# Ten weight pieces of the second layer issued from GpSimd's DMA queue

**Profile.** How to read it: one execution, slowest core, us unless ns; L and a number is a source line. 1 busy time by engine, 2 the same in 40 slices (tenths; PEclk the granted TensorE clock), 3 DMA queues, 4 the chain that set the end, 5 groups by cost and what they waited for, 6 DMA issues and landing times.

```text
span 282.7 us, 3479 instructions; the slowest of 8 cores (277.5 to 282.7 us)
## 1 busy us (share of the span) xinstructions
PE 253.6 (90%) x1374; PEld 165.6 (59%) x1374; DVE 130.5 (46%) x156; ACT 113.0 (40%) x165; POOL 98.4 (35%) x45
## 2 busy tenths in 40 slices
PE   0799998897999999998999999987999996899963
PEld 0534566435888888886877646523665653555531
DVE  0509007458699999999599631312211110000001
ACT  2302218477978777873984020451211110200002
POOL 1002000454799999999599700000000000000000
PEclk9999999999999999999999999999999999999998
DMA  6999999999999999999999999999999999999971
GB/s 166 305 308 357 328 334 351 330 342 340 335 332 335 326 325 341 337 344 328 352 341 330 349 325 333 332 313 343 327 359 323 341 336 352 337 345 299 299 227 39
DMA packets 13679, 90.24 MB, mean 319 GB/s; under 512 B 1552, under 2 KB 1680, under 8 KB 3424
## 3 DMA queue, kind: packets, MB, share of 16 engines
q1 hardware_dynamic: 13440, 89.69, 95.2%
q10 hardware_dynamic: 224, 0.33, 0.5%
HBM read 89.76 MB, written 0.26 MB: 318 GB/s over the span
## 4 chain that ended last, share of the span: by engine, by line
PE 47%; DMA 24%; DVE 22%; ACT 4%; issue 1%; SPq 0%; ACTq 0%
DVE w_lo L561 15%; DMA late<-in_w_dn 12%; PE banks L824 10%; DMA raw<-in_w_dn 10%; PE banks L768 7%; PE banks L789 6%; PE banks L797 5%; PE banks L780 4%; DMA tabs<-in_tabs 3%; PE banks L815 2%; PE banks L772 2%; ACT w_hi L389 2%; PE banks L856 2%; DVE work L695 2%; PE banks L846 1%; DVE work L693 1%
## 5 line engine op out<-in xcount | busy, mean ns | idle before, releaser
L554 POOL TENSOR_TENSOR w_lo<-raw,w_hi 128x640 fp32r<-128x640 f32 x33 | 95.1, 2914 | 37.3 <-ACT w_hi L389 37.3
L561 DVE TENSOR_TENSOR w_lo<-raw,w_hi 128x1408 fp32r<-128x1408 f32 x33 | 77.2, 2370 | 11.7 <-ACT w_hi L389 11.6
L389 ACT ACTIVATE w_hi<-raw 128x2048 fp32r<-128x2048 f32 x33 | 62.6, 1915 | 9.3 <-PE banks L797 5.1
L789 PE MATMUL banks<-late,x_own 128*64 128x256 f32 x208 | 24.2, 382 | 3.8 <-DMA late<-in_w_gu 3.0
L797 PE MATMUL banks<-w_hi,x_hi 128*128 128x512 f32 x88 | 24.6, 401 | 0.9 <-ACT x_hi L452 0.9
L797 PE MATMUL banks<-w_hi,x_lo 128*128 128x512 f32 x88 | 23.6, 390 | 0.0
L797 PE MATMUL banks<-w_lo,x_hi 128*128 128x512 f32 x88 | 23.6, 390 | 0.0
L789 PEld LDWEIGHTS banks<-late,x_own 128*64 128x64 f32 x208 | 14.9, 137 | 11.2 <-issue 4.1
L732 DVE SCALAR_TENSOR_TENSOR work<-banks,rstd,work 128x128 f32<-128x128 f32 x11 | 3.9, 351 | 37.2 <-ACT work L510 37.2
L789 PE MATMUL banks<-raw,x_own 128*64 128x256 f32 x176 | 20.5, 383 | 0.3 <-DMA raw<-in_w_gu 0.3
L510 ACT ACTIVATE work<-banks,rstd 128x128 f32<-128x128 f32 x11 | 4.1, 369 | 37.4 <-PE banks L789 37.4
(11 more groups left out here) (179 smaller groups left out, 291.4 us busy)
## 6 DMA issues: line engine op xcount, KB each, us to landing
raw<-in_w_gu SPq DMA_DIRECT2D x31, 1024.0 KB, 31.0
late<-in_w_gu SPq DMA_DIRECT2D x13, 1024.0 KB, 28.3
raw<-in_w_dn SPq DMA_DIRECT2D x11, 1024.0 KB, 11.0
late<-in_w_dn SPq DMA_DIRECT2D x7, 1024.0 KB, 33.4
raw<-in_w_in SPq DMA_DIRECT2D x6, 1024.0 KB, 8.3
late<-in_w_in SPq DMA_DIRECT2D x4, 1024.0 KB, 17.2
late<-in_w_o SPq DMA_DIRECT2D x4, 1024.0 KB, 26.2
raw<-in_w_o SPq DMA_DIRECT2D x4, 1024.0 KB, 8.5
```

What stands on the lines that cost most here:

```text
L389: a.activation(w_hi[:, place(n), :], piece(n), ACT.Copy).then_inc(hi_ready, 1)
L554: g_.tensor_tensor(w_lo[:, place(n), LO_DVE:], piece(n)[:, LO_DVE:], w_hi[:, place(n), LO_DVE:].bitcast(F32), ALU.subtract).then_inc(lo_po ...
L561: v.tensor_tensor(w_lo[:, place(n), 0:LO_DVE], piece(n)[:, 0:LO_DVE], w_hi[:, place(n), 0:LO_DVE].bitcast(F32), ALU.subtract).then_inc(lo_ ...
L789: mm = pe.matmul(into[h * CH:(h + 1) * CH, 0:HALF], x_own[:, k0 + k, 0:CH], piece(n)[:, k * BANK + h * HALF:k * BANK + (h + 1) * HALF], st ...
```

**Old kernel.**

| what | value |
|---|---|
| time, median of 3 runs | 283.29 us (283.18 to 283.61) |
| profiled execution, its own time | 284.86 us |
| span of its slowest core (core 3) | 282.7 us; cores 277.5 to 282.7 us |
| busy: PE, DVE, ACT, POOL | 253.6, 130.5, 113.0, 98.4 us |
| SyncE's queue (q1) | 89.69 MB, 95.2% of the 16 DMA engines' span |
| HBM traffic | 318 GB/s over the span |
| granted TensorE clock, means of the cores | 0.995 to 0.999 |

**Task.**

```python
h = _rmsnorm(x, norm_mix[l])
z = h @ w_in[l]
...
a = _window_sink_attention(q, k, v, attn_sink[l], bias)
m = _multiscale_pool(p, pool_w[l], pool_scale[l])
x = x + jnp.concatenate([a, m], axis=-1) @ w_o[l]
h = _rmsnorm(x, norm_ffn[l])
x = x + (jax.nn.silu(h @ w_gate[l]) * (h @ w_up[l])) @ w_down[l]
```

**Change tried.** Pieces 61, 63, ..., 79 (ten pieces) are issued by GpSimd, after its last split of the first layer, each on the same condition as before (`piece_done` at n - 18) and with a semaphore of its own. SyncE skips them and issues all others in the same order. TensorE waits for the piece's own semaphore where it is one of the ten. Buffers, sizes and the arithmetic are the same.

```diff
--- before.py
+++ after.py
@@ -236,6 +236,9 @@
         squares_summed = sem("squares_summed")
         fold_ready = sem("fold_ready")
 
+
+        by_pool = range(NP + RING, LAST - 3, 2)
+        loaded_by_pool = {n: sem(f"loaded_by_pool{n}") for n in by_pool}
         loaded = [sem(f"loaded{i}") for i in range(RING)]
         part_loaded = {n: [sem(f"part_loaded{n}_{i}") for i in range(1, PARTS[n])] for n in PARTS}
         hi_ready = sem("hi_ready")
@@ -323,7 +326,7 @@
             return raw[:, i, :] if i < RAW else late[:, i - RAW, :]
 
         def landed(n):
-            return 16 * sum(buffer_of(i) == buffer_of(n) for i in range(n + 1))
+            return 16 * sum(buffer_of(i) == buffer_of(n) and i not in by_pool for i in range(n + 1))
 
         def parts(n):
             return PARTS.get(n, 1)
@@ -341,20 +344,22 @@
         def halves(e, h):
             return 2 * e + h + 1
 
+        sources = []
+        for l in range(L):
+            sources += [w_in[l, i] for i in range(N_KVP + N_P2 + N_Q)] + [w_o[l, i] for i in range(N_O)]
+            sources += [w_gu[l, i] for i in range(N_GU)] + [w_dn[l, i] for i in range(N_DN)]
         block = ctx.enter_context(nc.Block())
 
         @block.sync
         def _(sp):
-            sources = []
-            for l in range(L):
-                sources += [w_in[l, i] for i in range(N_KVP + N_P2 + N_Q)] + [w_o[l, i] for i in range(N_O)]
-                sources += [w_gu[l, i] for i in range(N_GU)] + [w_dn[l, i] for i in range(N_DN)]
             sp.dma_start(x_home[:, :], xT_in).then_inc(xT_loaded, 16)
             for n, source in enumerate(sources):
                 if n == 4:
                     sp.dma_start(pool_rows[0:CH, :], pool_own_in).then_inc(pool_loaded, 16)
                     sp.dma_start(pool_rows[BAND:P, :], pool_older_in).then_inc(pool_loaded, 16)
                     sp.dma_start(pool_w_sb[:, :, :, :], pool_w).then_inc(pool_loaded, 16)
+                if n in by_pool:
+                    continue
                 if n < EARLY + RAW:
                     pass
                 elif n == EARLY + RAW:
@@ -553,6 +558,9 @@
                 g_.wait_ge(hi_ready, split_count(n))
                 g_.tensor_tensor(w_lo[:, place(n), LO_DVE:], piece(n)[:, LO_DVE:],
                                  w_hi[:, place(n), LO_DVE:].bitcast(F32), ALU.subtract).then_inc(lo_pool, 1)
+            for n in by_pool:
+                g_.wait_ge(piece_done, n - RING + 1)
+                g_.dma_start(piece(n), sources[n]).then_inc(loaded_by_pool[n], 16)
 
         @block.vector
         def _(v):
@@ -749,6 +757,8 @@
             def arrived(n, part=0):
                 if part:
                     pe.wait_ge(part_loaded[n][part - 1], 16)
+                elif n in by_pool:
+                    pe.wait_ge(loaded_by_pool[n], 16)
                 else:
                     pe.wait_ge(loaded[buffer_of(n)], landed(n))
```

**Effect.** The edit cost 4.2% of the run time.

| what | before | after |
|---|---|---|
| time, median | 283.26 us (4 runs, 283.18 to 283.61) | 295.40 us (4 runs, 295.24 to 295.64) |
| ratio, 95% interval | | 1.0422 (1.0389 to 1.0456) |
| profiled execution, its own time | 284.86 us | 295.37 us |
| span of its slowest core | 282.7 us (core 3) | 293.6 us (core 4) |
| granted TensorE clock, means of the cores | 0.995 to 0.999 | 0.969 to 0.986 |

What follows compares the result with a forecast made beforehand. The weight stream sets the second layer's pace; after the change TensorE starves until piece 60 lands, then its own work bounds: 229 + 25 (gate, up) + 3 (awaited pieces) + 31 (down) + 5 (tail) = 293 us, range 284 to 301.

Steps and rivals of the forecast that it cites:

- The two queues would share the DMA engines evenly: Second-layer weight stream: SyncE's and GpSimd's queues each get about half, so pieces needed next arrive every 6.3 us, not 3.13.
- TensorE would starve from about 202 us: Second layer: needed pieces come every 6.3 us while TensorE needs one every 1.93 us, so it starves from about 202 us.
- piece 60 would land near 229 us in place of 203: Second-layer weight stream: piece 61 and later moved pieces overtake queued 51 to 60, so piece 60 lands near 229 us.
- eight pieces as forecast: Weight stream: about eight of the ten moved pieces have landed too when piece 60 lands near 229 us.
- 25 us for gate and up: Second layer after piece 60: 13 gate and up pieces at 1.93 us, 25 us of TensorE's own work.
- 3 us for even pieces still awaited: Gate and up after piece 60: a little more where even pieces are still awaited, 3 us in the sum.
- The down projection was put at 31 us: Down projection: eleven pieces with warming products, about 2.95 us from start to start, worked as 30 us, summed as 31.
- the tail was put at 5 us: End of the kernel, after the down projection: a tail of 5 us.
- The sum of 293 us: Whole kernel: 229 + 25 + 3 + 31 + 5 = 293 us, about 10 us more; span put at 289 to 297 against 282.7.
- A lead once lost would not be won back: Down projection: already nearly back to back, so TensorE cannot recover its lost lead there; span 289 to 297 us against 282.7.
- The rival, that GpSimd's queue would be served so little that nothing moves: DMA engines: order stays nearly the same while SyncE's queue is full, end stays at 283.3 us; within 0.2% got 0.10.
- Another rival: GpSimd's software queue, named with the experiments: each transfer costs more; three moved pieces would give about 287 us. No chance given.

**Why the prediction was right, and what it missed.**

The main cause of the 12.1 us is the order in which the pieces land. Ten pieces that TensorE needs late were given a queue of their own, went past those that it needed next, and took up TensorE's lead, the time by which a piece lands before it is needed. With all pieces on SyncE's queue, but in nearly the order in which the change makes them land, the ratio was 1.0387, against 1.0422 with the change; with the ten on GpSimd's queue, but each held back until the third piece ahead of it had landed, it was 1.0075.

Point by point:

- The two queues would share the DMA engines evenly. They moved 5.05 MB each between 182 and 212 us, at 338 GB/s together. The page "DMA: Bandwidth & Descriptors" of the Trainium skill, section "Queues, rings and completion order", says that a DMA engine takes the queues for which it has work in turn, a packet each time. By that rule a queue that is empty but for one piece gets half of the stream at once, however much waits in the other, and the trace agrees.
- TensorE would starve from about 202 us, and piece 60 would land near 229 us in place of 203. The first wait for a piece ended at 203.42 us and the one for piece 60 at 228.42 us. By then 61, 63, ..., 75 had landed, eight pieces as forecast: piece 75 was issued at 212.49 us and 77 only at 224.75 us, and moved pieces landed 11 to 15 us after their issue.
- From there the work would be TensorE's own, 25 us for gate and up and 3 us for even pieces still awaited. From 228.42 to 258.17 us it took 29.8 us, with 3.9 us of waits for even pieces (those left to SyncE), the last before 244.53 us. The down projection was put at 31 us, and from 258.17 to 288.44 us it took 30.3 us; the tail was put at 5 us and took 5.2. The sum of 293 us met a span of 293.6 us. The working of the down projection does not hold as written: eleven pieces at 2.95 us would be 32.5 us, not 30, and the sum took 31. Only eight of the eleven have warming products, and 8 x 2.95 + 3 x 1.93 = 29.4 us; that 31 lay only 0.7 us from what was measured is in part luck.
- A lead once lost would not be won back, because the down projection is nearly back to back. With its warming products left out (two products ahead of eight of its eleven pieces, whose result nothing reads) the changed kernel fell from 1.0422 to 1.0045, while the kernel before stayed where it was (0.9993). In the kernel before they fill time in which TensorE would wait for pieces; in the changed one they are 1.18 us of work on the path for each of eight pieces. So the order of landing costs 12 us only while TensorE has this extra work: with it left out of both kernels the changed one is slower by some 0.5% (1.0045 against 0.9993, measured on two chips).
- The rival, that GpSimd's queue would be served so little that nothing moves, did not happen; it would have left 283.3 us. Another rival, a price for each transfer by GpSimd's software queue, falls with only three pieces moved: 0.9973 (0.9945 to 1.0001), where the 4.22% shared out evenly over the ten ask for 1.0127. The lead of about 10 us took in the three pieces, 9.4 us of the stream.

Two more things were off. The sum was one of span, given as a time: the profiled execution's own time lies 1.8 us above the span after the change and 2.2 us before it, and so 293 us was forecast where 295.4 us came. And the clock was not in the sum: between waits of 3 to 4 us TensorE's granted clock was 0.83 from 210 to 230 us (1.00 before), and one piece took 3.54 us in place of 1.95. On this core, the slowest, the end did not feel it: waits for data came behind it, and from 244.53 us, where a landing let TensorE go for the last time, to 280 us the clock was 1.00. That is read from the trace; no run took the clock by itself. It is not always free: with nearly the same order of pieces on SyncE's queue alone, the three pieces that followed the last wait on the slowest core took 7.58 us in place of 6.00.

Open is the remainder. With the moved pieces held back the kernel was still 0.75% slower, and 0.52% (0.21 to 0.83) when they were let go two pieces sooner. In both runs TensorE waited for no weight piece but moved ones in the stretch that sets the end. That fits pieces that land after their turn: let in beside a queue that is full, with the hold at three pieces, each moved piece up to 74 landed within 0.6 us of the piece behind it, where two pieces of one queue land 3.1 us apart. A lowered clock behind the last wait is in it too, 1.6 us on the slowest core of both profiled executions. Since another core, which did not have it there, was only 1.0 and 0.6 us shorter, it can account for at most that much of their spans. That the software queue costs a little of its own was not excluded.

**What to carry to other kernels.**

A deep queue of prefetches is an order as well as a store: before a transfer is given a second queue, count what stands ahead of it in the first. Here the empty queue got half of the stream at once and took it from what was needed next. Full DMA engines and an unchanged number of bytes did not mean that the time held; look for the consumer's lead at each piece and for where it is spent. How much delay is free can be read from the trace, piece by piece, as landing against use: here 10 us at piece 60, which three overtaking pieces used up without a loss and ten did not.

**What the runs showed of the hardware.**

GpSimd's issue of a 1 MB piece held it for 0.53 us (0.70 for the first), but no byte of the new queue moved before 171 us, where the first piece had been issued at 167.25 us, and moved pieces landed 11.2 to 15.0 us after issue. At half of 338 GB/s, 1 MB is 6.2 us of transfer; if each had some 4 us ahead of its first byte, as the first one did, about 1 to 5 us are left for the rest (an estimate). The section "Latency and other measured facts" of the same page of the Trainium skill gives about 1 us to the first byte for DMAs of GpSimd; beside DMA engines that were full it was over 3.7 us here, and the measurement decides. Why it was longer no run shows. Issuing a piece sooner did not bring it in its turn either: released three pieces of the stream ahead (9.4 us) the moved pieces took 11.4 to 14.5 us to land, released five ahead (15.7 us) most took 16.0 to 18.9 us.

Two queues at once brought no more bandwidth than one: 338 GB/s with both, 335 GB/s before. The section "Issuing engines are not separate DMA queues" of the same page of the Trainium skill says that transfers run on the same 16 DMA engines and interleave whichever engine started them; the trace agrees.
